# In the input projection the means of squares move into the middle of the next unit, and one bank of value rows is read earlier

**Profile.** How to read it: one execution, slowest core, us unless ns; L and a number is a source line. 1 busy time by engine, 2 the same in 40 slices (tenths; PEclk the granted TensorE clock), 3 DMA queues, 4 the chain that set the end, 5 groups by cost and what they waited for, 6 DMA issues and landing times.

```text
span 1804.1 us, 33419 instructions
## 1 busy us (share of the span) xinstructions
PE 1786.8 (99%) x13885; PEld 1747.2 (97%) x13885; DVE 1249.1 (69%) x1852; ACT 716.4 (40%) x1215; POOL 96.5 (5%) x127
## 2 busy tenths in 40 slices
PE   7999999999999999999999999999999999999999
PEld 6998888999999999999999999999999999999999
DVE  6357775467766666878686784767666687868674
ACT  6333343155433333524243347743333352424331
POOL 1200000140000000000000133200000000000000
PEclk9999999999999999999999999999999999999999
DMA  6310112322444335754435212243443474444522
GB/s 213 103 48 24 36 36 62 93 84 90 145 154 143 133 139 172 258 182 169 151 136 184 82 58 81 67 150 137 150 162 132 161 270 160 163 147 163 167 96 97
DMA packets 138679, 234.44 MB, mean 130 GB/s; under 512 B 6832, under 2 KB 85088, under 8 KB 134784
## 3 DMA queue, kind: packets, MB, share of 16 engines
q1 hardware_dynamic: 135040, 222.99, 35.8%
q0 software_dynamic: 3200, 9.21, 1.8%
q10 hardware_dynamic: 288, 0.09, 0.0%
HBM read 161.07 MB, written 71.47 MB: 129 GB/s over the span
## 4 chain that ended last, share of the span: by engine, by line
PE 93%; ACT 2%; DVE 2%; issue 1%; DMA 1%; POOL 0%; ACTq 0%; SPq 0%; DVEq 0%; POOLq 0%
PE out L874 19%; PE out L876 19%; PE out L875 19%; PE scores L876 5%; PE scores L875 5%; PE scores L874 5%; PE turned L876 5%; PE turned L875 5%; PE turned L874 5%; PE turned L1057 1%; PE scores L1005 1%; PE turned L1039 1%; PE out L1333 1%; DMA wide<-in_w_up 1%; ACT b_hi L1754 0%
## 5 line engine op out<-in xcount | busy, mean ns | idle before, releaser
L874 PE MATMUL out<-b_hi,ring 128*128 128x268 f32 (+1 forms) x2048 | 584.2, 285 | 0.9 <-ACT keep_a L1641 0.8
L876 PE MATMUL out<-b_hi,ring 128*128 128x268 f32 (+1 forms) x2048 | 585.0, 286 | 0.0
L875 PE MATMUL out<-b_lo,ring 128*128 128x268 f32 (+1 forms) x2048 | 584.6, 285 | 0.0
L1590 ACT ACTIVATE ring<-wide 128x512 fp32r<-128x512 f32 x360 | 218.5, 626 | 534.2 <-DVE wide L2292 216.5
L874 PEld LDWEIGHTS out<-b_hi,ring 128*128 128x128 f32 x2048 | 385.8, 188 | 1.6 <-DVE ring L2303 1.5
L876 PEld LDWEIGHTS out<-b_hi,ring 128*128 128x128 f32 x2048 | 385.3, 188 | 0.0
L875 PEld LDWEIGHTS out<-b_lo,ring 128*128 128x128 f32 x2048 | 385.2, 188 | 0.0
L2303 DVE TENSOR_TENSOR ring<-wide,ring 128x512 fp32r<-128x512 f32 x360 | 245.3, 689 | 129.2 <-ACT ring L1590 128.3
L874 PE MATMUL out<-act_hi,w_hi 128*128 128x352 f32 (+2 forms) x656 | 219.7, 335 | 9.0 <-DVE act_lo L2011 7.9
L875 PE MATMUL scores<-b_lo,ring 128*128 128x268 f32 (+1 forms) x784 | 223.8, 285 | 0.0
L875 PE MATMUL turned<-b_lo,ring 128*128 128x268 f32 (+1 forms) x784 | 223.8, 285 | 0.0
(11 more groups left out here) (221 smaller groups left out, 2597.3 us busy)
## 6 DMA issues: line engine op xcount, KB each, us to landing
wide<-in_w_up SPq DMA_DIRECT2D x32, 1024.0 KB, 6.0
wide<-in_w_down SPq DMA_DIRECT2D x32, 1024.0 KB, 5.2
b_full<-h_dram SPq DMA_DIRECT2D x28, 1072.0 KB, 5.0
b_full<-h_dram SPq DMA_DIRECT2D x28, 1056.0 KB, 5.2
h_dram<-hid SPq DMA_DIRECT2D x64, 268.0 KB, 2.1
h_dram<-hid SPq DMA_DIRECT2D x64, 264.0 KB, 2.1
h_dram<-hid SPq DMA_DIRECT2D x16, 804.0 KB, 3.7
h_dram<-hid SPq DMA_DIRECT2D x16, 792.0 KB, 3.7
```

The costliest lines, as they stand in the source:

```text
L874: nc.tensor.matmul(out, lhs[0], rhs[0], start=first, stop=False, skip_group_check=skip)
L875: nc.tensor.matmul(out, lhs[0], rhs[1], start=False, stop=False, skip_group_check=skip)
L876: return nc.tensor.matmul(out, lhs[1], rhs[0], start=False, stop=last, skip_group_check=skip)
L1590: nc.scalar.activation(cells(ring, n, 0), left_source(U, q), ACT.Copy).then_inc(left_hi, 1)
```

**Starting point.**

| what | value |
|---|---|
| median of 3 runs | 1805.78 us (1805.7 to 1806.02) |
| the profiled execution's own time | 1805.87 us |
| its span | 1804.1 us |
| granted clock, mean | 1.0 |
| PE busy | 1786.8 us (99%) |
| DVE busy | 1249.1 us (69%) |
| ACT busy | 716.4 us (40%) |
| share of PE in the chain that ended last | 93% |

**Task.**

```python
def rmsnorm(x, g):
    xf = x.astype(jnp.float32)
    y = xf * lax.rsqrt(jnp.mean(xf * xf, axis=-1, keepdims=True) + EPS)
    return (y * g.astype(jnp.float32)).astype(x.dtype)
...
        h = rmsnorm(x, norm_mix[layer])
        if layer % 2 == 0:
            z = h @ w_in_even[i]
            xa, gc, gb, q, k, v = jnp.split(z, SPLITS, axis=-1)
            ya, cbuf = short_conv(xa, gc, gb, conv_st[i], conv_w[i])
            q = rmsnorm(q.reshape(B, T, N_HEADS, HEAD_DIM), q_norm[i])
            k = rmsnorm(k.reshape(B, T, N_KV, HEAD_DIM), k_norm[i])
            v = v.reshape(B, T, N_KV, HEAD_DIM)
```

**Patch.** The averages of a piece's squares move from between two units to the middle of a unit (ahead of its fifth chunk): those of the first piece from behind unit 1 into unit 2, those of the other two from behind units 3 and 6 into units 4 and 7. The average of head unit m moves from behind unit m + 2 into the middle of unit m + 3; that of unit 15 stays behind unit 17. On VectorE the v rows of unit 1 are written (and their bank freed) right behind the k rows of unit 0 and ahead of the eight low halves of the third piece, where they stood behind those and behind the scaling of unit 3.

```diff
--- before.py
+++ after.py
@@ -956,22 +956,26 @@
                     ins_ = nc.tensor.transpose(scores[0:m_, r % 2, at_:at_ + k], in_, ident[0:k, 0:k])
                 ins_.then_inc(setup_turned, 1)
 
-            done_heads = 0
             for m in range(18):
                 grp, p, i = m // 9, (m % 9) // 3, m % 3
                 w = 3 * grp + i
                 if p == 0:
                     wait_step(w)
-                unit_output(m, w, PIECES[p], normed_k=p if m < 9 and i == 0 else None)
-                if m in (3, 6):
-                    norm_stats(p)
-                while done_heads < len(HEAD_NORMS) and HEAD_NORMS[done_heads][0] < m - 1:
-                    head_stats(done_heads)
-                    done_heads += 1
-                if m == 1:
-                    pe.wait_ge(ident_in, 16)
-                    pe.wait_ge(mean_in, 16)
-                    norm_stats(0)
+                def means(part):
+                    heads = [h for h in range(len(HEAD_NORMS)) if HEAD_NORMS[h][0] == m - 3]
+                    if part == 0 and m == 2:
+                        pe.wait_ge(ident_in, 16)
+                        pe.wait_ge(mean_in, 16)
+                        norm_stats(0)
+                    if part == 0 and m in (4, 7):
+                        norm_stats(p)
+                    if part == 0:
+                        for h in heads:
+                            head_stats(h)
+
+                unit_output(m, w, PIECES[p], normed_k=p if m < 9 and i == 0 else None, midway=means)
+                if m == 17:
+                    head_stats(HEAD_NORMS.index((15, 2)))
                 if m == 11:
 
                     pe.wait_ge(out_freed, 8)
@@ -2064,9 +2068,10 @@
                     dve.wait_ge(out_ready, m + 1)
                     nc.vector.tensor_tensor(acc, acc, rs[:, c0:c1], ALU.mult).then_inc(head_scaled, 1)
                     dve.wait_ge(head_scaled, heads.index(m) + 1)
-                if m >= 2:
+                if m >= 2 and m != 3:
                     finish(m - 2)
                 if m == 2:
+                    finish(1)
                     for pair in range(4):
                         norm_split_lo(2, pair)
                 if m in (1, 4):
```

**Effect.** The kernel needs nearly the same time, 0.4% more.

The changed kernel took 1813.47 us (median of 6 runs, 1812.42 to 1813.85) against 1805.97 us for the kernel before beside it (6 runs, 1805.7 to 1806.43): 7.5 us slower, ratio 1.004, 95% interval 1.003 to 1.005. Its profiled execution was the fastest of the six, 1812.42 us with a span of 1810.6 us, 6.5 us above the span before.

The account below looks back on a forecast made before the run. The prediction took TensorE to bound the kernel; +1.1 + 0.8 + 2.0 + 1.0 + about 1.0 us of smaller slips, less 2.9 us of removed waits, gave +3.0 us: 1808.8 us, range 1806.0 to 1810.8.

Parts of the forecast that it names:

- the sum for units 2 to 6: Terms for units 2 to 6: +1.1 us in unit 2, +0.8 us for the later root, less 2.9 us of removed waits.
- the three waits that the change removes: TensorE's unit-boundary waits for sums of squares, first v rows' bank and first head's squares: 1.4 + 1.0 + 0.5 = 2.9 us saved.
- The first piece's average was free where it stood: Ahead of unit 2 it fills a hole until low weights are done; in mid-unit 2 it adds some 1.1 us.
- Its root comes later: The first piece's root, then scaling, second piece's squares and unit 0's bank, come 0.8 us later; unit 4 waits for that bank.
- ScalarE reaches the third piece's squares 2 us late: Head unit 2's root goes first; unit 7 starts about 1 us late, unit 8's v bank costs another 1 us: +2.0 us.
- A head average takes 2.55 us to free the bank: From mid-unit m + 3 to unit m + 4 only about 2.4 us remain; some eight boundaries lose 0.1 to 0.2 us each, about 1 us.
- The way to the other side: If VectorE and ScalarE have more room, unit 7 and head boundaries don't wait; removed waits outweigh 1.1 us: about 1804.0 us.
- unnamed smaller slips: A term of about +1.0 us in the sum for smaller slips, with no place in the kernel given.

**Why the prediction was wrong.**

The direction was right, and so were the places, but the size was not: 3.0 us slower (1808.8 us, range 1806.0 to 1810.8) was forecast, and 7.5 us (1813.47 us against 1805.97 us) was measured, 6.2 us in a repeat (1812.17 us against 1806.0 us). The step that failed is the sum for units 2 to 6. It priced the wait of unit 4 for its bank at 0.8 us, and took off in full the 2.9 us of the three waits that the change removes (for the sums of squares, for the first v bank, for the first head's squares). With 1.1 us for unit 2 that is a gain of 1.0 us; measured was a loss of 0.96 us.

The main cause of the outcome: averages were put half a unit later, and through ScalarE's roots and VectorE's writes the banks came late that TensorE needs for a later unit. With the head averages one unit earlier but still in mid-unit the kernel took 1808.67 us (+2.54 us); with the three averages of the pieces' squares put back between the units as well it took 1805.63 us against 1806.0 us, no difference. So the late head averages cost 3.5 to 4.8 us (1812.17 or 1813.47 less 1808.67), the averages of the squares some 3 us, and for the head averages the place inside a unit nothing. Of the 3 us, 1.1 us is not a late bank: the first piece's average has left a hole that it had filled for nothing.

Point by point. Delays are read at the last matmul of a unit, where both kernels have done the same work.

- *The first piece's average was free where it stood, and costs about 1.1 us in unit 2.* Right: 1.08 us (the delay grew from 0.31 us at unit 1 to 1.39 us at unit 2). TensorE now stands 1.46 us for low weights ahead of unit 2.
- *Its root comes later, 0.8 us, and the wait for the sums comes back as a wait for the bank of unit 0.* The mechanism was right, and 0.8 us was near for the start of unit 4: 31.90 to 33.17 us, 0.92 us beyond the 0.35 us by which unit 1 was late already. But the start isn't the price. The second piece's average, which filled 30.80 to 31.90 us ahead of unit 4, now runs inside it (0.91 us), and unit 4 stands for 2.67 us where TensorE had stood 0.98 us for the sums. By its last matmul unit 4 added 1.68 us; the sum had +0.8 us less that 0.98 us, -0.2 us, so it was 1.9 us too small here. It also took off 0.39 us of waiting for the first piece's sums, which lay inside the hole and so had cost nothing.
- *ScalarE reaches the third piece's squares 2 us late, unit 7 starts 1 us late, and unit 8 loses another 1 us: 2.0 us.* Right and near: the squares began at 42.06 us in place of 39.44 us, TensorE waited 1.37 us for a bank at unit 7 and 0.38 us at unit 8, and the two units added 1.64 and 0.62 us, 2.26 us.
- *A head average takes 2.55 us to free the bank and only 2.4 us are left, so eight or so boundaries lose 0.1 to 0.2 us each, 1.0 us.* Right, a little low: the average at 86.31 us freed the bank at 88.94 us, 2.63 us later, while the unit's last matmul began 2.39 us after the average (88.70 us). Units 14 to 17 lost 0.91 us, 0.23 us each, and units 9 and 10 another 0.4 us.
- *Not in the prediction by name:* ScalarE copies the turned v rows only after the root of unit 9's head average. With that average in unit 12, the copy came at 78.68 us in place of 71.94 us, and the second turning behind unit 12 waited 1.03 us for it; unit 13 added 1.2 us. With the head averages in mid-unit alone the wait was 1.03 us too; with them one unit earlier it was gone. The sum's 1.0 us of unnamed smaller slips covers this by luck.
- *Not in the prediction either:* after the wait of 2.7 us ahead of unit 4 the granted clock was 0.5 for some three microseconds in the repeat's trace, 1.5 us of loss, and 1.0 in the first trace. Seven of the twelve executions of the changed kernel are listed with a mean clock of 0.999, as that trace is (median 1813.45 us), five with 1.0 (1811.81 us).
- *The way to the other side, 1804.0 us, if VectorE and ScalarE had more room,* had no support: the k rows of unit 0 ended at 33.12 us, and unit 4 started at 33.17 us.

The forecast beside the first trace, by stretches of the projection:

| stretch | forecast, us | measured, us |
|---|---|---|
| up to unit 1, ahead of the change | 0 | +0.3 |
| units 2 to 6 | 1.1 + 0.8 - 2.9 = -1.0 | +1.0 |
| units 7 and 8 | +2.0 | +2.3 |
| banks of the heads, units 9, 10 and 14 to 17 | +1.0 | +1.3 |
| turning of the v rows, unit 13 | +1.0 (unnamed slips) | +1.2 |
| sum | +3.0 | +6.1 |

The two kinds of average make each other worse. The averages of the squares alone in mid-unit cost 2.56 us (1.5 us in the executions listed with a clock of 1.0), the head averages alone 2.25 us, both with the early v bank, which alone was worth 0.7 us (not told from nothing by the runs). At a clock of 1.0 the parts add up to 1.5 + 2.25 + 0.7 = 4.5 us, and the whole cost 5.8 us (1811.81 us against 1806.0 us). In the traces the rest sits in units 7 and 8: they added 2.26 us in the whole, but 0.33 us with the squares' averages alone and 0.56 us with the head averages alone, 1.4 us less in sum. That fits a wait that needs both, the second piece's average late and the late head root of unit 2 ahead of the third piece's squares. It is read from traces and not shown by a run of its own, and the trace of the squares' averages alone had the low clock. The low clock adds to this: in the whole kernel the delay of unit 4 passes on to unit 7 (its start 3.07 us late in the repeat against 1.89 us), while with the head averages earlier a trace with the same low clock has unit 7 only 1.85 us late. Why the clock fell in some executions and not in others isn't known.

**What to carry to other kernels.**

A wait ahead of a small operation on the critical engine shows that its input is late; moving the operation behind more work removes the wait, and whoever consumes its result inherits the delay. Follow the result round to the next thing the critical engine needs (here root, scaling, bank, four units later) and compare its latency with what work is left; here 2.63 us stood against 2.39 us up to the last matmul. In the sum, count either waits or delays, never both, and read a delay where both kernels have done the same work: the start of unit 4 was 1.27 us late, its last matmul 2.36 us, as the moved work was still to come. Look through the other engines' lists for unrelated work that stands behind the moved step.

**What the runs showed of the hardware that had not been expected.**

Matmuls of another group in the middle of an accumulation into another bank cost what they cost between two units: the step from a head average to the next matmul was 0.32 us between units (55.62 to 55.94 us before) and 0.33 us inside one (61.35 to 61.68 us after), and 13 head averages in mid-unit left the time unchanged (1805.63 us against 1806.0 us).

TensorE's granted clock fell to 0.5 in unit 4 in three traces. In the repeat of the change and with the head averages earlier TensorE had stood for 2.66 and 2.68 us, up to the start of the unit. With the squares' averages alone it had stood for 2.04 us and worked again for some 1.5 us before the clock fell. In the first trace of the change the clock stayed at 1.0 around a wait of 2.67 us. In the traces of the kernels that keep the squares' averages between the units, the longest wait of TensorE in this stage after its start is 1.75 us, and the clock stays at 1.0. At 0.5 the 352-column matmuls followed each other at 0.29 us, at 1.0 at 0.16 us. The Trainium skill, page "TensorE: Matmul & The Clock Gate", section "What's actually happening", says that a gate sets this clock by how busy the engine has been of late, at half rate when idle; the three traces at 0.5 agree with it, and the fourth shows that the same wait need not bring it about.
